# Another order for the start, and a divided last norm, in a kernel that runs two transformer blocks

### What is the reference?

```python
def first_block(x, ln_in_g, ln_in_b, w_in, ...):
    h = layer_norm(x, ln_in_g, ln_in_b)
    for layer in range(DEPTH):
        proj = h @ w_in[layer]
        ...  # pooling and stick-breaking attention, w_out, norm
        ...  # SwiGLU in layer 0, top-2-of-8 experts in layer 1, norm
    return h

def rms_norm(x, g):
    xf = x.astype(jnp.float32)
    y = xf * lax.rsqrt(jnp.mean(xf * xf, axis=-1, keepdims=True) + EPS)
    return (y * g.astype(jnp.float32)).astype(x.dtype)

def second_block(x, ...):
    for l in range(DEPTH):
        ...  # recurrence, dilated attention, w_out
        h2 = rms_norm(x, norm2_g[l])
        x = x + jnp.square(jax.nn.relu(h2 @ w_up[l])) @ w_down[l]
    return rms_norm(x, final_norm_g)
```

### What was edited?

The two gains of the first norm move from ScalarE's queue to SyncE's, behind `x` and ahead of the weights. The identity and ones (`const_shared`) are ScalarE's first load; constants, vectors and router are issued later, between the casts, and are waited for at piece 4. TensorE repeats a matmul of no use (`tensor_spin`) 12 times ahead of the first transposes, 8 times between the tiles and 3 times behind them (0, 0 and 4 before). VectorE takes the moments of both tiles first, then finds both roots together, and makes the first low part of weights, then the halves of `x[1]`, then the other low parts. The first chunk's six groups of eight matmuls are ordered so that each waits for its own operands. At the end, VectorE multiplies tile 0 and the left half of tile 1 by the weight of the last norm before their root is there, and finds tile 0's root before it adds tile 1's residual. ScalarE then scales those by the root; VectorE scales the right half of tile 1 and multiplies its weight in, in one operation as before. Three stores take the place of two.

```diff
+def tensor_first_chunk(k, bank):
+
+    T, st, out = k.nc.tensor, k.weights, tile2(k.banks[bank])
+    pieces = [st.views(half)[1:] for half in range(2)]
+    st.next_piece = 2
+
+    def part(half, w, x):
+        for j in range(2):
+            for kk in range(KT // 2):
+                i = half * (KT // 2) + kk
+                mm = T.matmul(out[:, j, :], pieces[half][w][:, kk, j * P:(j + 1) * P], k.x[x][:, i, :],
+                              start=(i == 0 and j == 0 and w == 0 and x == 0), stop=(half == 1 and w == 1 and kk == 3),
+                              skip_group_check=True)
+        return mm
+
+    T.wait_ge(st.cast, 1)
+    T.wait_ge(k.sem("x_high_made"), 3)
+    part(0, 0, 0)
+    T.wait_ge(st.low_made, 1)
+    part(0, 1, 0)
+    T.wait_ge(st.cast, 2)
+    T.wait_ge(k.sem("x_high_made"), 4)
+    part(1, 0, 0)
+    T.wait_ge(k.sem("x_made"), 3)
+    part(0, 0, 1).then_inc(k.used, 1)
+    T.wait_ge(k.sem("x_made"), 4)
+    part(1, 0, 1)
+    T.wait_ge(st.low_made, 2)
+    part(1, 1, 0).then_inc(k.used, 1)
+
+
...
 def vector_layer_norm(k, t, gains_ready, src=None):
...
+    vector_moments(k, t, src)
+    V.wait_ge(*gains_ready)
+    vector_centre(k, t, src)
+    vector_root(k, var, rstd)
+    vector_scale(k, t)
+
+
...
 def tensor_mixer(k, m, layer):
...
-    T.wait_ge(k.sem("loaded_consts"), 32)
-    tensor_transposes(k, k.h, [norm_ready(k, t) for t in range(TT)], 3, (4, 11, 2) if layer else (0, 0, 4))
+    tensor_transposes(k, k.h, [norm_ready(k, t) for t in range(TT)], 3, (4, 11, 2) if layer else (12, 8, 3))
+    if layer == 0:
+        tensor_first_chunk(k, MIXER_BANKS[0])
+        tensor_mixer_step(k, m, layer, 0)
+        tensor_mixer_step(k, m, layer, 1)
     for c, (name, j, _) in enumerate(MIXER_COLS):
+        if layer == 0 and c == 0:
+            continue
+        if layer == 0 and c == 2:
+            T.wait_ge(k.sem("loaded_consts"), 32)
         for half in range(2):
...
 def scalar_mixer(k, m, layer):
...
-    scalar_transposes(k)
+    if layer:
+        scalar_transposes(k)
...
+            if layer == 0 and p == 4:
+                A_.wait_ge(k.sem("loaded_consts"), 32)
...
 def vector_mixer(k, m, layer):
...
-    vector_transposes(k)
+    if layer:
+        vector_transposes(k)
     for p in range(16 + KT - TAIL):
+        if layer == 0 and p == 4:
+            k.nc.vector.wait_ge(k.sem("loaded_consts"), 32)
         vector_lows(k, k.weights, base + p + PAIRS - 1)
         vector_mixer_step(k, m, layer, p)
...
 def vector_mlp(k, m, layer):
...
-    vector_add(k, SUMS, 1, (k.used, base + 2 * NT2))
+    if layer + 1 < DEPTH:
+        vector_add(k, SUMS, 1, (k.used, base + 2 * NT2))
...
 def sync_first(k):
...
-def scalar_first(k, const):
-    q = k.nc.scalar
     for i, name in enumerate(("ln_in_g", "ln_in_b")):
         q.dma_start(k.gains[:, i, :], k.A[name].partition_broadcast(P)).then_inc(k.sem("loaded_start"), 16)
+
+
+def scalar_first(k, const):
+
+    q = k.nc.scalar
     q.dma_start(k.shared, k.A["const_shared"]).then_inc(k.sem("loaded_shared"), 16)
+    for t in range(TT):
+        scalar_layer_norm(k, t)
+    scalar_casts(k, k.weights, 0)
+    scalar_transposes(k, (0,))
+    scalar_casts(k, k.weights, 1)
     q.dma_start(const, k.A["const_first"]).then_inc(k.sem("loaded_consts"), 16)
     q.dma_start(k.vecs, k.A["vecs"]).then_inc(k.sem("loaded_consts"), 16)
     q.dma_start(k.router, k.A["moe_router"][0].rearrange("(k p) e -> p k e", p=P)).then_inc(
         k.sem("loaded_router"), 16)
+    scalar_transposes(k, (1,))
+    scalar_casts(k, k.weights, PAIRS - 1)
+
+
+def vector_roots(k):
+
+    V, own = k.nc.vector, k.own_dve
+    v, r = (k.stats[:, 0:32].rearrange("p (t c) -> p t c", t=TT)[:, :, c:c + 1] for c in (15, 14))
+    step = k.stats[:, 58:60].unsqueeze(2)
+    k.inverted += TT
+    V.wait_ge(k.sem("root"), k.inverted)
+    V.reciprocal(r, r).then_inc(own.sem, 1)
+    V.wait_ge(own.sem, own.up())
+    V.tensor_tensor(step, r, r, ALU.mult).then_inc(own.sem, 1)
+    V.wait_ge(own.sem, own.up())
+    V.tensor_tensor(step, step, v, ALU.mult).then_inc(own.sem, 1)
+    V.wait_ge(own.sem, own.up())
+    V.tensor_scalar(step, step, -0.5, 1.5, ALU.mult, ALU.add).then_inc(own.sem, 1)
+    V.wait_ge(own.sem, own.up())
+    V.tensor_tensor(r, r, step, ALU.mult).then_inc(own.sem, 1)
+    V.wait_ge(own.sem, own.up())
+
+
+def vector_first(k):
+
+    V, own = k.nc.vector, k.own_dve
+    V.memset(k.rms_eps, RMS_EPS).then_inc(own.sem, 1)
+    own.up()
     for t in range(TT):
-        scalar_layer_norm(k, t)
-    scalar_casts(k, k.weights, PAIRS - 1)
-    q.wait_ge(k.sem("loaded_consts"), 32)
-
-
-def vector_first(k):
-    k.nc.vector.memset(k.rms_eps, RMS_EPS).then_inc(k.own_dve.sem, 1)
-    k.own_dve.up()
-    for t in range(TT):
-        k.nc.vector.wait_ge(k.sem(f"loaded_x{t}"), 16)
-        vector_layer_norm(k, t, (k.sem("loaded_start"), 32))
+        V.wait_ge(k.sem(f"loaded_x{t}"), 16)
+        vector_moments(k, t, k.h[:, t, :])
+    V.wait_ge(k.sem("loaded_start"), 32)
+    vector_centre(k, 0, k.h[:, 0, :])
+    vector_roots(k)
+    vector_scale(k, 0)
+    vector_centre(k, 1, k.h[:, 1, :])
+    V.wait_ge(own.sem, own.n)
+    vector_scale(k, 1)
+    vector_lows(k, k.weights, 0)
+    vector_transposes(k)
     vector_lows(k, k.weights, PAIRS - 1)
-    k.nc.vector.wait_ge(k.sem("loaded_shared"), 16)
-    k.nc.vector.wait_ge(k.sem("loaded_consts"), 32)
-
-
-def final_norm(k):
-    q, V, s = k.nc.scalar, k.nc.vector, k.nc.sync
+    V.wait_ge(k.sem("loaded_shared"), 16)
+
+
+def vector_final_norm(k, m):
+
+    V, own, h, gain = k.nc.vector, k.own_dve, k.h, k.gains[:, 0, :]
+    made = []
+    V.wait_ge(k.sem("loaded_final"), 16)
+    for t, cols in ((0, slice(0, D)), (1, slice(0, D // 2))):
+        if t:
+            vector_add(k, SUMS, 1, (k.used, N_PIECES))
+        V.wait_ge(k.sem("residual"), 4 * k.residuals - 2 + 2 * t)
+        V.tensor_tensor(m.xn[:, t, cols], h[:, t, cols], gain[:, cols], ALU.mult).then_inc(own.sem, 1)
+        own.up()
+        rstd = vector_rms_root(k, t)
+        made.append(own.n)
+    cols = slice(D // 2, D)
+    V.scalar_tensor_tensor(out=h[:, 1, cols], in0=h[:, 1, cols], scalar=rstd, in1=gain[:, cols], op0=ALU.mult,
+                           op1=ALU.mult).then_inc(k.sem("final_half"), 1)
+    return made
+
+
+def scalar_final_norm(k, m, made):
+
+    q = k.nc.scalar
     q.wait_ge(*norm_ready(k, 1))
-    for t in range(TT):
+    for t, cols in ((0, slice(0, D)), (1, slice(0, D // 2))):
         scalar_rms(k, t, k.gains[:, 1, :], norm_source(k, t))
-    k.normed += 1
-    for t in range(TT):
-        vector_rms(k, t, k.h[:, t, :], k.gains[:, 0, :], (k.sem("loaded_final"), 16))
-        s.wait_ge(*norm_ready(k, t))
-        s.dma_start(k.A["out"][0, t * P:(t + 1) * P, :], k.h[:, t, :]).then_inc(k.sem("stored"), 16)
-    s.wait_ge(k.sem("stored"), 16 * TT)
+        q.wait_ge(k.own_dve.sem, made[t])
+        q.activation(k.h[:, t, cols], m.xn[:, t, cols], ACT.Copy, scale=rms_columns(k, t)[1]).then_inc(
+            k.sem("final_scaled"), 1)
+
+
+def sync_final(k):
+    s, half = k.nc.sync, D // 2
+    for t, cols, ready in ((0, slice(0, D), (k.sem("final_scaled"), 1)), (1, slice(0, half), (k.sem("final_scaled"), 2)),
+                           (1, slice(half, D), (k.sem("final_half"), 1))):
+        s.wait_ge(*ready)
+        s.dma_start(k.A["out"][0, t * P:(t + 1) * P, cols], k.h[:, t, cols]).then_inc(k.sem("stored"), 16)
+    s.wait_ge(k.sem("stored"), 16 * 3)
```

More of the change, by code:

```diff
@@ L540, in vector_layer_norm, with vector_moments @@
     src = h[:, t, :] if src is None else src
+    vector_moments(k, t, src)
[3 more added lines that the diff above has]
+    vector_scale(k, t)
+def vector_moments(k, t, src):
+    V, own = k.nc.vector, k.own_dve
+    st, mv, rstd, var = norm_columns(k, t)
     for i in range(2):
@@ L547, in vector_layer_norm, with vector_centre, vector_scale @@
     V.tensor_scalar(var, mv[:, 1:2], LN_EPS, None, ALU.add).then_inc(k.sem("variance"), 1)
[L548 to L554, removed]
+def vector_centre(k, t, src):
+    st, mv, rstd, var = norm_columns(k, t)
+    k.nc.vector.scalar_tensor_tensor(out=k.h[:, t, :], in0=src, scalar=mv[:, 0:1], in1=k.gains[:, 0, :],
+                                     op0=ALU.subtract, op1=ALU.mult).then_inc(k.own_dve.sem, 1)
+    k.own_dve.up()
+def vector_scale(k, t):
+    st, mv, rstd, var = norm_columns(k, t)
+    k.nc.vector.scalar_tensor_tensor(out=k.h[:, t, :], in0=k.h[:, t, :], scalar=rstd, in1=k.gains[:, 1, :],
+                                     op0=ALU.mult, op1=ALU.add).then_inc(k.sem("normed"), 1)
 def scalar_layer_norm(k, t):
@@ L1657, in scalar_rms, with vector_rms_root @@
     A_.activation(rstd, ss, ACT.Sqrt, scale=1.0 / D, bias=k.rms_eps).then_inc(k.sem("root"), 1)
-def vector_rms(k, t, dst, gain, gains_ready):
+def vector_rms_root(k, t):
     V = k.nc.vector
@@ L1668, in vector_rms @@
     vector_root(k, mean, rstd)
+    return rstd
+def vector_rms(k, t, dst, gain, gains_ready):
+    V = k.nc.vector
```

(25 more changed lines are left out.)

### What did one profiled run look like?

How to read it: one execution, slowest core, us unless ns; L and a number is a source line. 1 busy time by engine, 2 the same in 40 slices (tenths; PEclk the granted TensorE clock), 3 DMA queues, 4 the chain that set the end, 5 groups by cost and what they waited for, 6 DMA issues and landing times.

```text
span 2160.7 us, 31792 instructions
## 1 busy us (share of the span) xinstructions
PE 2121.8 (98%) x13336; PEld 1907.5 (88%) x13336; DVE 1542.2 (71%) x1736; ACT 1337.1 (62%) x1580; POOL 42.6 (2%) x44
## 2 busy tenths in 40 slices
PE   6999999999999999999999899999999999999998
PEld 6899989888888888888888799998998999998986
DVE  5565565699999899989999676666554676666544
ACT  4544436588878887887878474564553654755543
POOL 0000000100000000000000000000110000000100
PEclk9999999999999999999999999999999999999999
DMA  8455554499999999999999555544655465545652
GB/s 280 136 189 186 195 173 144 127 360 361 344 354 371 332 374 349 367 342 358 367 362 372 169 181 167 172 147 142 201 202 192 159 196 170 167 138 158 193 195 78
DMA packets 301591, 511.46 MB, mean 237 GB/s; under 512 B 10496, under 2 KB 177536, under 8 KB 301440
## 3 DMA queue, kind: packets, MB, share of 16 engines
q1 hardware_dynamic: 296464, 498.63, 67.7%
q10 hardware_dynamic: 4976, 10.70, 1.5%
HBM read 503.53 MB, written 1.05 MB: 234 GB/s over the span
## 4 chain that ended last, share of the span: by engine, by line
PE 94%; DVE 5%; issue 1%; ACT 0%; DMA 0%; DVEq 0%; ACTq 0%
PE bank L390 28%; PE bank L392 28%; PE bank L391 28%; PE bank L1756 1%; PE bank L417 1%; PE bank L1352 1%; PE bank L1231 1%; DVE w_low L370 1%; PE bank L423 1%; PE bank L1289 1%; DVE h L553 1%; DVE h L549 1%; DVE stats L542 1%; PE bank L2019 0%; PE bank L1995 0%
## 5 line engine op out<-in xcount | busy, mean ns | idle before, releaser
L370 DVE TENSOR_TENSOR w_low<-raw,w_high 128x1024 fp32r<-128x1024 f32 x938 | 1135.9, 1222 | 420.9 <-ACT w_high L359 405.5
L359 ACT CAST w_high<-raw 128x1024 fp32r<-128x1024 f32 x938 | 979.8, 1052 | 452.4 <-PE bank L392 430.0
L390 PE MATMUL bank<-x,w_high 128*128 128x256 f32 x1712 | 481.6, 281 | 0.0
L391 PE MATMUL bank<-x,w_high 128*128 128x256 f32 x1712 | 477.9, 279 | 0.0
L392 PE MATMUL bank<-x,w_low 128*128 128x256 f32 x1712 | 477.5, 279 | 0.0
L390 PE MATMUL bank<-w_high,x 128*128 128x512 f32 (+1 forms) x976 | 342.9, 351 | 0.0
L392 PE MATMUL bank<-w_high,x 128*128 128x512 f32 (+1 forms) x976 | 338.6, 347 | 0.0
L391 PE MATMUL bank<-w_low,x 128*128 128x512 f32 (+1 forms) x976 | 338.4, 347 | 0.0
L390 PEld LDWEIGHTS bank<-x,w_high 128*128 128x128 f32 x1712 | 321.9, 188 | 0.4
L391 PEld LDWEIGHTS bank<-x,w_high 128*128 128x128 f32 x1712 | 321.9, 188 | 0.2
L392 PEld LDWEIGHTS bank<-x,w_low 128*128 128x128 f32 x1712 | 321.8, 188 | 0.0
(11 more groups left out here) (326 smaller groups left out, 2555.2 us busy)
## 6 DMA issues: line engine op xcount, KB each, us to landing
raw<-in_moe_wd SPq DMA_DIRECT2D x88, 1024.0 KB, 5.5
raw<-in_w_in SPq DMA_DIRECT2D x84, 1024.0 KB, 5.2
raw<-in_moe_wg SPq DMA_DIRECT2D x80, 1024.0 KB, 5.4
raw<-in_moe_wu SPq DMA_DIRECT2D x80, 1024.0 KB, 5.4
raw<-in_w_up SPq DMA_DIRECT2D x32, 1024.0 KB, 5.4
raw<-in_w_down SPq DMA_DIRECT2D x32, 1024.0 KB, 4.9
raw<-in_w_out SPq DMA_DIRECT2D x16, 1024.0 KB, 4.9
raw<-in_ffn_wg SPq DMA_DIRECT2D x11, 1024.0 KB, 5.3
```

The lines of the kernel that those rows point to most:

```text
L359: q.copy(high, raw).then_inc(st.cast, 1)
L370: q.tensor_tensor(low, raw, high.bitcast(F32), ALU.subtract).then_inc(st.low_made, 1)
L390: T.matmul(out, stationary[0], moving[0], start=start, stop=False, skip_group_check=True)
L391: T.matmul(out, stationary[0], moving[1], start=False, stop=False, skip_group_check=True)
```

### How fast was the old version?

| what | us |
|---|---|
| measured, median of three | 2161.53 |
| the profiled execution | 2162.1 |
| its span | 2160.7 |
| TensorE (PE) busy in the span | 2121.8 |
| VectorE (DVE) busy | 1542.2 |
| ScalarE (ACT) busy | 1337.1 |

### What happened to the run time?

Run time stayed within half a per cent, down by 0.2%.

The changed kernel takes 2157.62 us, the median of 17 runs (2156.62 to 2158.54); the kernel before takes 2161.94 us in 17 runs (2161.51 to 2163.10). The ratio is 0.998 with a 95% interval of 0.9973 to 0.9986, so the difference of 4.32 us is real, and it is 0.1998% of the time before. The profiled execution took 2156.99 us, and its span is 2155.7 us, 5.0 us less than before.

The account below looks back on a forecast made before the run. TensorE was taken to set the time between the ends, so only work ahead of its first and behind its last useful matmul counts: 2161.5 - 3.7 (start) - 1.4 (end) = 2156.4 us, between 2154.0 and 2159.6 us.

Parts of the forecast that it names:

- a start which comes earlier is kept: Whole kernel: time gained ahead of TensorE's first useful matmul should stay, since TensorE paces the later stages; no separate size.
- The forecast's way to a slower kernel: Start: repeats overshoot, late load issues delay the halves, the start gives nothing, constants stall piece 4 by 6 us; 2166 us.
- The start, 3.7 us: Start: both tiles normed by about 15 us, first chunk at 19 to 21 us; gain 2 to 4 us, 3.7 taken.
- its two lines from the kernel before: TensorE at the start: eight transposes of one tile took 1.94 us, eight short repeated matmuls 2.44 us.
- Three low parts of weights put behind the halves of x, 3.7 us in all: VectorE at the start: three of four low parts, about 1.2 us each, move behind the x halves.
- That the repeats make TensorE a link of the chain: Start: 8 repeats between the tiles take 3.5 to 5 us, 3 behind them 1.3 to 1.8 us.
- The end, 1.4 us: Last norm: root without queueing, last scaling in two halves and smaller last stores together gain 1.4 us.
- The root no longer queues: End: tile 1's root need not queue behind tile 0's scaling, about 0.6 us.
- The two halves side by side: End: the last scaling of 1.28 us becomes two halves side by side, 0.64 us less.
- the smaller last stores: End: smaller last stores were counted within the 1.4 us gain, with no size of their own.
- the chance of over 0.2%, given as 0.63: Whole kernel: chance 0.63 of faster by over 0.2%, beside 0.34 within 0.2% and 0.03 slower by over 0.2%.

### Why was the prediction right, and where its terms were off?

The predicted time was 2156.4 us, within 2154.0 to 2159.6 us, as 3.7 us from the start and 1.4 us from the end. Measured are 2157.62 us against 2161.94 us, 4.3 us less.

**The main cause is the new order of the first norm on VectorE, with loads that come earlier for it.** Before, VectorE ended the norm of tile 1 at 17.84 us and the first useful matmul came at 23.14 us; after the change the norm ends at 15.14 us and the matmul comes at 19.43 us. What shows it: with the repeated matmuls as before, the changed kernel takes 2157.0 us, and with the norm put back tile by tile as well 2160.2 us. Those 3.2 us are the largest share found for any one part, and the trace has 2.9 us of them when the first chunk is over: 2.14 us by the norm itself, the rest by repeats and first matmuls that took longer on TensorE. Without the norm's new order, all else of the start brought 0.9 us (2160.18 us against 2161.05 us with the divided last norm alone). The moments of tile 1 fit into the time in which VectorE otherwise idles for the gains, 2.64 us in that run. They fit only if tile 1 of x is there first: with the first loads in the old order VectorE could begin on it at 9.16 us instead of 6.40, that tile was normed at 16.78 us instead of 15.37, and the kernel took 2159.18 us instead of 2157.00. The gains themselves land hardly earlier (VectorE begins on them at 9.15 us, 9.68 before). The parts of the start overlap, so their shares do not add up. What the new order of the first chunk's matmuls brings was not measured alone.

**That a start which comes earlier is kept: right.** From the first matmul behind the first chunk to the last add it was 2123.47 us before and is 2123.22 us after. In all eight traces this stretch is between 2123.2 and 2123.6 us, while it begins anywhere from 23.50 to 28.88 us, so TensorE paces all between. The forecast's way to a slower kernel had the late constants stall the fifth piece of weights by 6 us; they did not. Issued at 14.20 and 14.57 us, constants and vectors landed 7.4 and 7.5 us later, before even the second chunk began at 25.22 us.

**The start, 3.7 us: right in its size, though not in its sum.** The traces have 3.71 us at its first matmul and 3.59 us at its end. The steps came as put or at the low ends of their ranges: tile 0 normed at 12.63 us (12.5 forecast), tile 1 at 15.14 us (15), transposes 1.04 us a tile (1 to 2), eight repeats 3.62 us (3.5 to 5), three repeats 1.46 us (1.3 to 1.8). But these ranges add up to a first chunk at 19.3 to 23.3 us, not at the 19 to 21 us that the forecast names. With the lengths of its two lines from the kernel before (1.94 us for eight transposes; 2.44 us for eight repeated matmuls, so 4.88 us for sixteen and 1.83 us for six) the sum is 23.1 us, which is no gain at all. The 3.7 us hold only because the work on TensorE ran at its short lengths in all these steps, for which the forecast names no line; in that it was lucky. The twelve repeats ahead have no term in it: tile 0's transposes began 0.49 us behind its norm, and 0.16 us behind it with the repeats as before.

**Three low parts of weights put behind the halves of x, 3.7 us in all: mostly hidden.** The 3.71 us in the chain of the kernel before stand for four low parts, not three. With all four low parts ahead of the halves again, the first chunk took 6.29 us instead of 5.80, and the span grew by 0.5 us: the first half of the chunk needs only the halves that ScalarE writes. The median of that run is 1.9 us higher, and no trace shows why.

**That the repeats make TensorE a link of the chain: right, and it costs more than was needed.** The forecast also named, as the way to a slower kernel, that the repeats between and behind the tiles overshoot. Those between the tiles do: tile 1 waits from 15.14 to 17.45 us. With three repeats instead of eight between the tiles the kernel takes 2155.5 us, 2.15 us less. A start that gains nothing did not come. Nor do the new repeats bring the gain: with their numbers as before the kernel takes 2157.0 us, no more than the changed one, since longer transposes (1.94 us) and shorter waits cancel. With three between the tiles, though, it is 1.5 us faster than that: the short lengths stay and nothing waits for the repeats.

**The end, 1.4 us: right in its mechanism, too large in its size.** With the divided norm alone the kernel takes 2161.05 us, 0.93 us less than the 2161.98 us of the kernel before beside it; the traces have 8.42 us before and 7.26 us after from tile 1's add to the end, 1.16 us. The root no longer queues: its first step began 0.63 us behind ScalarE's root before (2155.70 against 2155.07 us) and now runs beside it, at 2150.95 us; the last scaling starts 3.73 us behind the add instead of 4.43, so 0.70 us for 0.6 forecast. The two halves side by side take 0.75 us at most instead of 1.28: 0.53 us for 0.64 forecast. The term that failed is the smaller last stores, the 0.16 us that are left of the 1.4: from the end of the last scaling to the end of the span it is 2.78 us after and was 2.71 us before, so they gave nothing. A store of half the bytes lands in 2.1 to 2.3 us where a whole one takes 2.6, but two of them now stand behind the last scaling on the same queue, and the second is issued 0.4 us later. The parts of the end were not taken back one by one; these sizes are read from the traces.

**On the chance of over 0.2%, given as 0.63:** the measured gain of 4.32 us is 0.1998% and so falls a hair short of that bound, with an interval of 0.14% to 0.27%. The forecast gain was 5.1 us, so 0.8 us of it are missing: 0.5 us at the end (0.93 us with the divided norm alone, for 1.4 forecast), and 0.3 us in what is left for the start, which is less than the runs of one kernel spread. The last 0.4 us of the 1.2 us between 2156.4 and 2157.62 us come from the kernel before, which took 2161.94 us in 17 runs and not 2161.5.

The Trainium skill, in "DMA: Bandwidth & Descriptors", section "Issuing engines are not separate DMA queues", says that transfers started by the scalar and the sync engine run on the same 16 DMA engines and interleave. The traces agree: with 932 KB of constants taken off ScalarE's queue at the start, the weights on SyncE's queue, now behind the 1 MB of gains that ScalarE's queue carried before, reached the first cast at 12.16 us instead of 15.73.

### What carries over to other kernels?

When one engine paces the whole kernel, look first at the time ahead of its first and behind its last useful instruction; a microsecond gained ahead stayed in all traces here, within 0.35 us. Look in the timeline for what an engine could do while it idles for a load: the statistics of a norm need no gain, so take them for all tiles first, and let the tiles land ahead of the gains. Warm-up matmuls belong in a gap that the trace shows, and must end before the data come; count them again whenever the data come earlier. Here 12, 8 and 3 of them were no better than 0, 0 and 4, and 12, 3 and 3 were 1.5 us better.

### What did the runs show of the hardware that was not expected?

The transposes of one tile took 1.94 us without repeats ahead of them and 1.04 us with them, one matmul 421 ns against 272 ns at the median. The first six matmuls of the changed kernel's repeats took 631 ns at the median, those from 10.7 us on 379 ns. The profile's rows show a granted clock of 1.00, the upper of the two levels (2.4 GHz), in both kinds of stretch (before, 13.8 to 15.8 us; after, 5.3 to 7.6 and 13.1 to 14.1 us), so the granted clock in these rows does not tell the two lengths apart. Busy time and clock of TensorE in those windows of the kernel before and then after (window and its length in us, busy us and instructions, granted clock, DMA share, GB/s):

```profile
13.80:15.80 2.00, 1.94 (x8) 1.00 1.25 297
```

```profile
5.30:7.60 2.30, 2.30 (x6) 1.00 1.02 363
```

The median of the transposes in the kernel before (L467), of the first repeated matmuls in the kernel after (L486) and of its transposes (L498), each with what the instructions took at least, in the middle and at most:

```profile
L467 PE MATMUL bank<-shared,h x16: 417/421/477, 13.8 to 19.5; 128*128 128x128 f32 x16
```

```profile
L486 PE MATMUL bank<-shared x6: 631/631/792, 5.3 to 7.6; 128*128 128x256 f32 x6
```

```profile
L498 PE MATMUL bank<-shared,h x16: 272/272/273, 13.1 to 18.2; 128*128 128x128 f32 x16
```

The Trainium skill, in "TensorE: Matmul & The Clock Gate", section "What's actually happening", says that the array starts throttled and that activity releases it. The durations at the start agree in kind: the short ones appear there only behind work on TensorE. The granted clock of these rows, 1.00 in both, does not show it. With only the four repeats of before, the first eight matmuls of the chunk took 1.29 us, as in the changed kernel, so the repeats between the tiles are not what the chunk needed there. With the norm tile by tile, where TensorE idled 2.82 us before the second transposes, the same eight took 1.69 us, and the four repeats ahead of them 3.62 us instead of 3.04.

ScalarE's queue runs ahead of its compute: in the kernel before, loads that stand behind the four casts of x in the program were issued from 19.92 us on, while the first of those casts began at 20.89 us. So the three late issues of the change cost ScalarE nothing there: in the kernel after they stand at 14.20 to 15.51 us, beside two casts that precede them in the program (begun at 14.24 and 14.71 us), and its next cast waits 2.31 us for TensorE.
